# One stationary tile of 112 columns for a head's two keys in the recurrence of a two-block network

### What does this kernel compute?

```python
def _wkv_scan(r, decay, k, v, kk, a, reverse):
    B = r.shape[0]

    def step(S, inp):
        r_t, w_t, k_t, v_t, kk_t, b_t = inp
        sa = jnp.einsum('bhvk,bhk->bhv', S, kk_t)
        S = S * w_t[:, :, None, :] - sa[..., None] * b_t[:, :, None, :] + v_t[..., None] * k_t[:, :, None, :]
        return S, jnp.einsum('bhvk,bhk->bhv', S, r_t)

    xs = tuple(jnp.moveaxis(t, 1, 0) for t in (r, decay, k, v, kk, kk * a))
    S0 = jnp.zeros((B, H_B, N_B, N_B), jnp.float32)
    _, ys = lax.scan(step, S0, xs, reverse=reverse)
    return jnp.moveaxis(ys, 0, 1)
```

### What does the change do?

A head's `bet` and `kh` go side by side, with 16 empty columns between, into `side`, a stationary tile of 112 columns; the second head of a pair has them in the other order. One product crosses both with `kaprho`, and one transpose turns both. The solved rows and the value rows lie in one tile `uv` of 112 rows, so that state growth, output and right-hand side each take one matmul over both, where there were two. GpSimd writes `side` and sets up `uv` (it clears the own rows and copies the value rows of the other half); VectorE no longer scales `bet` and `kh`. In `uv` the solved rows are added by two ScalarE copies. VectorE masks the two heads' products one after the other, with the mask halves of the second head exchanged. The diff, without the declarations, the masks and the places where only names change:

```diff
+        ROWS_OF = [slice(0, N_B), slice(N_B, P)]
+        OWN = [slice(0, WC), slice(N_B, R)]
+        OTHER = [slice(N_B, R), slice(0, WC)]
...
                 chain = Chain(gp, pool)
                 c0 = COL1["k_a"]
                 ka = k.par1[:, c0:c0 + RT, None].to_broadcast([P, RT, WC])
+                for d in range(2):
+                    gp.memset(side[d][:, :, :], 0.0).then_inc(uv_blank, 1)
+                    gp.wait_ge(uv_blank, 2 * d + 1)
+                    gp.memset(uv[d][:, :, :, :], 0.0).then_inc(uv_blank, 1)
+                    gp.wait_ge(uv_blank, 2 * d + 2)
                 gp.wait_ge(cleared, 1)
                 for c, p in woven():
                     z, d = c % RING, c % 2
                     if p == 0:
-                        if c >= 2:
-                            gp.wait_ge(crossed, 2 * (c - 1))
-                        gp.tensor_tensor(bet[d][:, :, :], cut(kk, c), cut(rate[d], c),
-                                         ALU.mult).then_inc(rated, 1)
+                        chain.mark(gp.tensor_tensor(bet[d][:, :, :], cut(kk, c), cut(rate[d], c), ALU.mult))
                         chain(gp.tensor_tensor(kh[d][:, :, :], cut(rate[d], c), ka, ALU.mult))
                         chain(gp.tensor_tensor(kh[d][:, :, :], kh[d][:, :, :],
                                                one_less[:, :, None].to_broadcast([P, RT, WC]), ALU.add))
-                        gp.tensor_tensor(kh[d][:, :, :], kh[d][:, :, :], cut(key, c),
-                                         ALU.mult).then_inc(keyed, 1)
+                        chain(gp.tensor_tensor(kh[d][:, :, :], kh[d][:, :, :], cut(key, c), ALU.mult))
+                        gp.wait_ge(decays, 3 * c + 1)
+                        if c >= 2:
+                            gp.wait_ge(turned, 2 * (c - 1))
+                        for b in range(2):
+                            rows = ROWS_OF[b]
+                            for src, at in ((bet, OWN[b]), (kh, OTHER[b])):
+                                gp.tensor_tensor(side[d][rows, :, at], src[d][rows, :, :], e_neg[d][rows, :, :],
+                                                 ALU.mult).then_inc(staged, 1)
+                                gp.wait_ge(staged, 4 * c + 2 * b + 1 + (src is kh))
                         if c >= RING:
                             gp.wait_ge(solved, c - RING + 1)
                         gp.tensor_copy(inv[z][:, :, :, :].rearrange("p x f n -> p (x f) n"),
                                        k.eye2[:, None, :].to_broadcast([P, 2 * RT, WC])).then_inc(inv_set, 1)
+                        gp.wait_ge(inv_set, c + 1)
+                    elif p == 8:
+                        if c >= 2:
+                            gp.wait_ge(out_made, c - 1)
+                        gp.wait_ge(v_kept, (WN + 1) // 2)
+                        for b in range(2):
+                            gp.memset(uv[d][OWN[b], b, :, :], 0.0).then_inc(uv_set, 1)
+                            gp.wait_ge(uv_set, 4 * c + 2 * b + 1)
+                            gp.tensor_copy(uv[d][OTHER[b], b, :, :], v_tok[OTHER[b], chunk(c), :].rearrange(
+                                "p (f n) -> p f n", f=RT)).then_inc(uv_set, 1)
+                            gp.wait_ge(uv_set, 4 * c + 2 * b + 2)
 
             @block.scalar
             def _(act):
...
                     z, d, n = c % RING, c % 2, c // RING
                     if p == 0:
                         if c >= 2:
-                            act.wait_ge(staged, c - 1)
+                            act.wait_ge(staged, 4 * (c - 1))
+                            act.wait_ge(paired, c - 1)
                         act.activation(e_neg[d][:, :, :], cut(sig[d], c), ACT.Exp,
                                        scale=DECAY).then_inc(decays, 1)
                         act.activation(e_pos[d][:, :, 1 - d:1 - d + WC], cut(sig[d], c), ACT.Exp,
...
                         act.activation(e_end[z][:, :, :], cut(sig[d], c)[:, :, end:end + 1], ACT.Exp,
                                        scale=-DECAY).then_inc(decays, 1)
                     elif p == 1:
-                        act.wait_ge(turned, c + 1)
-                        act.activation(tok[z][:, :, :, :].rearrange("p x f n -> p (x f n)"),
-                                       ps[0:R, bank_b(c, 1), :], ACT.Copy).then_inc(tok_kept, 1)
+                        for b, bank in enumerate((bank_b(c, 1), bank_a(c + 1))):
+                            act.wait_ge(turned, 2 * c + b + 1)
+                            act.activation(tok[z][:, b, :, :].rearrange("p f n -> p (f n)"),
+                                           ps[0:R, bank, 0:RT * N_B], ACT.Copy).then_inc(tok_kept, 1)
                     elif 3 <= p < 13 and p % 2:
                         level = (p - 1) // 2
                         act.wait_ge(x_made[z], WLEVELS * n + level + 1)
...
                                        scale=-1.0).then_inc(right_kept, 1)
                     elif p == 14:
                         act.wait_ge(solved, c + 1)
-                        act.activation(us[d][:, :, :].rearrange("p f n -> p (f n)"),
-                                       ps[0:R, bank_b(c, 1), 0:RT * N_B], ACT.Copy).then_inc(u_kept, 1)
+                        for b in range(2):
+                            act.activation(uv[d][OWN[b], b, :, :].rearrange("p f n -> p (f n)"),
+                                           ps[OWN[b], bank_b(c, 1), 0:RT * N_B], ACT.Copy).then_inc(u_kept, 1)
 
             @block.tensor
             def _(pe):
...
                             pe.wait_ge(y_kept, c - RING + 1)
                             pe.wait_ge(state_kept, c - RING + 1)
                             pe.wait_ge(grafted[z], WLEVELS * n)
-                        pe.wait_ge(staged, c + 1)
-                        for x, src in enumerate((bet, kh)):
-                            for f, hb, hw in heads():
-                                o = (x * RT + f) * N_B
-                                last = pe.matmul(ps[hw, b1, o:o + N_B], lhsT=src[d][hb, f, :],
-                                                 rhs=k.ident[hb, hb], start=True, stop=True)
-                        last.then_inc(turned, 1)
-                        for bank, src in ((a0, bet), (b0, kh)):
-                            for f, hb, hw in heads():
-                                last = pe.matmul(ps[hw, bank, f * 2 * WC:(f + 1) * 2 * WC],
-                                                 lhsT=src[d][hb, f, :],
-                                                 rhs=kaprho[z][hb, f, :, :].rearrange("p x n -> p (x n)"),
-                                                 start=True, stop=True)
-                            last.then_inc(crossed, 1)
+                        pe.wait_ge(staged, 4 * c + 4)
+                        pe.wait_ge(paired, c + 1)
+                        if c >= 1:
+                            pe.wait_ge(tok_kept, 2 * c)
+                        for f, b, hb, hw in heads():
+                            last = pe.matmul(ps[0:R, (a0, b0)[b], f * 2 * WC:(f + 1) * 2 * WC],
+                                             lhsT=side[d][hb, f, :],
+                                             rhs=kaprho[z][hb, f, :, :].rearrange("p x n -> p (x n)"),
+                                             start=True, stop=True)
+                            if f == RT - 1:
+                                last.then_inc(crossed, 1)
+                        if c >= 3:
+                            pe.wait_ge(grafted[(c - 3) % RING], WLEVELS * ((c - 3) // RING + 1))
+                        for f, b, hb, hw in heads():
+                            last = pe.transpose(ps[0:R, (b1, bank_a(c + 1))[b], f * N_B:(f + 1) * N_B],
+                                                side[d][hb, f, :], k.ident[hb, hb])
+                            if f == RT - 1:
+                                last.then_inc(turned, 1)
...
                         if c >= 2:
                             pe.wait_ge(state_kept, c - 1)
                             pe.wait_ge(y_kept, c - 1)
-                        for f in range(RT):
-                            o = slice(f * N_B, (f + 1) * N_B)
-                            for b in (0, N_B):
-                                pe.matmul(ps[b:b + WC, b0, o], lhsT=kaprho[z][b:b + N_B, f, 0, :],
-                                          rhs=state[d][b:b + N_B, f, :], start=True, stop=False)
-                            for b in (0, N_B):
-                                last = pe.matmul(ps[b:b + WC, b0, o], lhsT=by_kh[z][b:b + WC, f, 0, :],
-                                                 rhs=v_tok[b:b + WC, i, o], start=False, stop=True)
+                        pe.wait_ge(uv_set, 4 * c + 4)
+                        for f, b, hb, hw in heads():
+                            pe.matmul(ps[hw, b0, f * N_B:(f + 1) * N_B], lhsT=kaprho[z][hb, f, 0, :],
+                                      rhs=state[d][hb, f, :], start=(f == 0), stop=False)
+                        for f, b, hb, hw in heads():
```

(110 more changed lines are left out.)

6 lines of the change are left out of this document (2 added, 4 removed).

### What did one profiled run look like?

One profiled execution on the slowest core, in us unless ns is written; L12 is line 12 of the kernel. 1 busy time (PEld: TensorE's weight loads), 2 busy tenths in 40 slices (PEclk: granted clock), 3 DMA queues, 4 the chain that ended last, 5 costly groups with the idle time before them and its releaser, 6 DMA issues. The chain is left out here.

```text
span 3735.3 us, 75687 instructions
## 1 busy us (share of the span) xinstructions
PE 3204.0 (86%) x32538; PEld 2376.1 (64%) x32538; DVE 1687.3 (45%) x3124; ACT 876.1 (23%) x1808; POOL 373.7 (10%) x530
## 2 busy tenths in 40 slices
PE   4899799986873899799986873989998899999998
PEld 0666599864442666699764442557656688878843
DVE  2344455543113344355542115445457776566611
ACT  3122322212113112323121114133353311022200
POOL 0000121001111000121001112000025400000000
PEclk7999799997996999799998996999999999999999
DMA  8210300209996110300219994110010032222221
GB/s 320 70 46 28 139 5 5 82 15 357 392 404 172 34 34 27 137 5 5 82 59 359 390 395 123 34 47 24 29 52 1 10 115 79 91 68 91 77 70 46
DMA packets 175437, 421.93 MB, mean 113 GB/s; under 512 B 25795, under 2 KB 122435, under 8 KB 146579
## 3 DMA queue, kind: packets, MB, share of 16 engines
q1 hardware_dynamic: 156147, 383.22, 27.8%
q0 software_dynamic: 8736, 17.32, 1.8%
q10 hardware_dynamic: 10240, 16.79, 1.3%
HBM read 400.55 MB, written 50.54 MB: 121 GB/s over the span
## 5 line engine op out<-in xcount | busy, mean ns | idle before, releaser
L2052 PE MATMUL ps<-e_w,e_xt 128*64 128x256 f32 x1792 | 225.7, 408 | 68.6 <-DMA e_w<-in_moe_w 67.1
L2052 PEld LDWEIGHTS ps<-e_w,e_xt 128*64 128x64 f32 x1792 | 148.8, 148 | 166.7 <-issue 78.1
L732 PE MATMUL ps<-h,win 128*128 128x264 f32 x960 | 232.8, 396 | 17.2 <-DVE pad L881 15.6
L732 PEld LDWEIGHTS ps<-h,win 128*128 128x128 f32 x960 | 180.4, 193 | 67.7 <-issue 39.1
L2159 DVE TENSOR_TENSOR e_hid<-ps,e_silu 64x256 f32<-64x256 f32 x64 | 39.4, 616 | 401.8 <-ACT e_silu L2118 401.8
L3548 PE MATMUL ps<-ff_up,wt 128*128 128x512 f32 x352 | 152.2, 592 | 0.0
L3488 PE MATMUL ps<-h_lat,wt 128*128 128x256 f32 x544 | 133.4, 388 | 15.0 <-DMA wt<-in_w_in 8.3
L1440 DVE COPY_PREDICATED inv<-level,ps 112x384 f32<-112x384 int32 x176 | 103.3, 587 | 83.2 <-PE ps L1341 74.4
L1341 PE MATMUL ps<-inv,nt 48*48 48x48 f32 x3520 | 131.4, 207 | 6.8 <-issue 5.7
L3488 PE MATMUL ps<-h_lat,w_sums 128*128 128x256 f32 x544 | 130.1, 382 | 0.0
L2071 PE MATMUL ps<-e_w,e_hid_t 128*64 128x512 f32 x448 | 110.8, 613 | 20.5 <-DMA e_w<-in_moe_w 16.9
(11 more groups left out here) (621 smaller groups left out, 6880.0 us busy)
## 6 DMA issues: line engine op xcount, KB each, us to landing
e_w<-in_moe_w SPq DMA_DIRECT2D x168, 1024.0 KB
wmod<-in_w_mod SPq DMA_DIRECT2D x24, 1024.0 KB, 14.3
early<-in_moe_w SPq DMA_DIRECT2D x24, 1024.0 KB, 13.4
wt<-in_w_up SPq DMA_DIRECT2D x22, 1024.0 KB, 5.1
y_rows<-e_y ACTq DMA_DIRECT2D x128, 128.0 KB
win<-in_w_in SPq DMA_DIRECT2D x10, 1536.0 KB, 6.6
wt<-in_w_in SPq DMA_DIRECT2D x12, 1024.0 KB, 5.1
wt<-in_w_down SPq DMA_DIRECT2D x16, 704.0 KB, 4.6
```

The source lines that it names most:

```text
L732: last = pe.matmul(ps[:, 7, 0:HT], lhsT=ring[(s + 1) % 2][:, i, o:o + P], rhs=k.h[:, i, h * HT:(h + 1) * HT], start=(i == 0), stop=(i == K ...
L2052: last = pe.matmul(ps[half, 2 + z, 0:EH], lhsT=xt[z][:, f, :], rhs=w[:, f, :], start=(f == 0), stop=(f == KD - 1))
```

### How long did it take before?

| | |
|---|---|
| time, median of 3 | 3746.04 us |
| the profiled execution's span | 3735.3 us |
| PE busy | 3204.0 us (86%) |
| PE weight loads busy | 2376.1 us (64%) |
| DVE busy | 1687.3 us (45%) |
| ACT busy | 876.1 us (23%) |
| POOL busy | 373.7 us (10%) |

### Did it help?

The edit cost 2.0% of the run time.

With the change the kernel takes 3820.55 us (median of four, 3810.48 to 3832.49) against 3745.48 us before: 1.0203 times as long, 95% interval 1.0186 to 1.0221. The profiled execution has a span of 3822.8 us, 87.5 us more. The loss lies in the recurrence: the last output of its second layer was added at 1831.5 us before and is at 1921.0 us now, 89.5 us later.

What follows compares the result with a forecast made beforehand. The loop through GpSimd, not TensorE's work, was to bound the kernel: GpSimd's 6.6 us plus TensorE's 4.7 to 5.6, taken as 11.9 us. Saving 0.7 us on some 42 periods, less 3 us a layer, gave 3722 us, range 3692 to 3755.

Steps and rivals of the forecast that it cites:

- That GpSimd's order would close a loop and become the bound: Recurrence: GpSimd's in-order work waits for an older chain's output; the loop closes in 11.5 to 12.3 us and becomes the bound.
- TensorE's part of the loop: TensorE from the opening step to the next output: 6.8 us before, 4.7 to 5.6 us after.
- GpSimd's part: GpSimd from an output's end to the staged tiles: side products, old four products, memsets and copies, 6.6 us.
- the last key product: On GpSimd, one of the old four products, which were put at 2.4 us together.
- the forecast gain of 24 us: Whole kernel: 0.7 us on some 42 periods is 30 us, less 3 us a layer for a longer start.
- TensorE's savings: TensorE in each chain: shorter closing and opening steps; on TensorE alone a chain would cost 10.3 to 11.3 us.
- the closing step: State growth and output ending a chain: 32 and 48 instructions become 16 and 32, 2.35 us to about 1.25.
- The opening step: TensorE's start of a chain, 2.2 us before: half its matmuls go; about 1.0 us if row halves overlap, else 2.0.
- The right-hand side: TensorE's right-hand side in each chain: keeps its instruction count.
- The way to a slower kernel: GpSimd's short operations each 0.15 us longer, opening step not overlapping: loop 13.1 us, kernel 3770 us; slower given 0.19.
- The value rows: GpSimd's set-up of an older chain's value rows: two memsets and two copies, 1.5 us in all.
- the side products: GpSimd's multiplication of the four side tiles: four products at about 0.65 us each.

### Why was the prediction wrong?

The main cause of the measured 75 us: each chain's opening step waits on GpSimd, which in its fixed order first waits for an older chain's output, then sets up the value rows, and only then makes the keys' side tiles. That closes a loop: the chains end 14.8 us apart on average (14.34 us in the period from 548.38 to 562.72: 7.14 us on GpSimd, 6.65 us on TensorE, 0.55 us between them) where they ended 12.5 us apart. With nothing but the set-up of the value rows moved behind the next chain's side tiles in GpSimd's order, the kernel took 3676.12 us, 1.9% less than before the change. So the change without the loop is worth 72 us (3748.57 less 3676.12 on that chip), and the loop costs about 144 us (3820.55 less 3676.12).

- **That GpSimd's order would close a loop and become the bound** was forecast, and holds. GpSimd's new work and its wait put alone into the old kernel, ahead of the keys and with the narrow matmuls kept, gave 3870.98 us in a single run against 3748.57.
- **The failing step: TensorE's part of the loop, put at 4.7 to 5.6 us.** It measured 6.65 us (556.07 to 562.72). The term was summed from matmuls at full clock. But the forecast itself left TensorE idle for 0.6 to 1.6 us in every period (a loop of 11.9 us, less 10.3 to 11.3 us of work), and it put nothing on what follows such a gap. The gaps were longer than that, since GpSimd's part was. Behind a wait of 2.40 us the granted clock fell to 0.50 for about 3 us, behind other waits for up to 17 us. With ten independent matmuls in the gap the clock stayed at 1.00, the part took 5.1 us, inside the forecast, and the kernel 3752.79 us. So about 68 of the loop's 144 us come with the fallen clock, and about 77 us (3752.79 less 3676.12) are the loop at full clock. The filled kernel has more TensorE work, so the clock's part may be somewhat more. Of the 99 us between the forecast of 3722 us and the measured time, the clock is thus the larger part, and the next term accounts for about 30.
- **GpSimd's part, put at 6.6 us,** took 7.14 us, and 0.55 us went to the two hand-overs. Most of the excess is the last key product, 1.09 us where it took 0.60 before. Together 1.1 us a period more than assumed: even at full clock a period was 12.6 us, as long as before, and the forecast gain of 24 us would have been gone. Small slips in the sum don't matter beside this: the three terms of GpSimd's part add up to 6.5 us and not 6.6, and TensorE's 6.8 us less the forecast savings are 4.5 to 5.5 us and not 4.7 to 5.6.
- **TensorE's savings** were sized fairly as a sum, not term by term. Without the loop the closing step takes 1.63 us (forecast 1.25, before 2.35). The opening step takes 1.18 us (forecast 1.0 to 2.0, before 2.2): 16 crossing instructions in 0.86 us, 54 ns each against 41 before, and eight transposes in 0.32 us. That is near the forecast for two row halves that overlap, and far from the 2.0 us for halves that don't. The right-hand side, forecast to keep its count, went from 0.91 to about 1.15 us at the same count. The average period without the loop was 10.8 us, in the forecast 10.3 to 11.3.
- **The way to a slower kernel was named, but with the wrong means.** It wanted all of GpSimd's short operations to be 0.15 us longer and an opening step that doesn't overlap, 13.1 us a period. The value rows took 1.66 us (1.5 assumed) and the side products 2.58 us (2.6 assumed); only the last key product was much longer. The opening step was short, and the half clock, which that way left out, did the rest.

### What carries over to other kernels?

When work moves to an engine that runs a fixed order, write out its waits in that order: a wait for a late step of an old chain ahead of an early step of a new one ties the two into a loop, however idle the engine is (GpSimd was busy 42 to 52% in two stretches of 50 us). Put work that is needed late behind work that is needed early; setting up the value rows two steps later was worth 144 us. Where a forecast leaves TensorE idle for a microsecond or two in every period, price what follows the gap at the clock that such gaps leave behind them in a trace, not at full clock.

### What was not expected of the hardware?

Gaps shorter than 2 us were followed by the half clock: with the side products on VectorE it went to 0.68 and then 0.50 behind a gap of 1.77 us. But not every gap was. In the same run it stayed at 1.00 behind gaps of 1.76 and 1.85 us (before 603.57 and 670.95), and with GpSimd's new work alone in the old kernel behind one of 3.02 us (before 532.39). The gaps came every 12 to 17 us, with TensorE at work almost without a pause between them. Once it fell, the clock stayed low for 3 to 17 us with TensorE at work. The waits of up to 0.9 us that were left in the first layer's recurrence (480 to 690 us) once the value rows came later didn't show in the clock, which read 1.00 throughout. No run here shows what decides between these cases.

Products of two SBUF tiles on GpSimd and VectorE take longer when they run side by side. GpSimd's last key product takes 0.59 to 0.60 us undisturbed and 1.09 us when VectorE's two `kaprho` products, 0.34 and 0.35 us, run beside it (rows of both engines, with the change):

```profile
551.96 1.09 POOL L1246 TENSOR_TENSOR kh<-kh,u 128x192 f32<-128x192 f32 x1
551.99 0.34 DVE L1431 TENSOR_TENSOR kaprho<-kk,e_pos 128x192 f32<-128x192 f32 x1
552.26 0.35 DVE L1432 TENSOR_TENSOR kaprho<-u,e_pos 128x192 f32<-128x192 f32 x1
```

With GpSimd's new work and its wait alone in the old kernel, GpSimd's product kept its 0.59 us, and VectorE's took 0.66 and 0.74 us:

```profile
544.98 0.66 DVE L1429 TENSOR_TENSOR kaprho<-kk,e_pos 128x192 f32<-128x192 f32 x1
545.57 0.74 DVE L1430 TENSOR_TENSOR kaprho<-u,e_pos 128x192 f32<-128x192 f32 x1
...
545.50 0.59 POOL L1249 TENSOR_TENSOR kh<-kh,u 128x192 f32<-128x192 f32 x1
```

The Trainium skill, "SBUF — State Buffer", section "Who interferes with whom", says that a VectorE instruction with two SBUF inputs contends with a GpSimd instruction that reads SBUF. These rows agree: with the change GpSimd pays 0.50 us, in the other kernel VectorE 0.7 us over the two. Which of them pays stays open. With the value rows set up later, a side product of GpSimd started 0.25 us ahead of VectorE's first product and still took 1.31 us, while VectorE's kept 0.34 and 0.35 us.
